# Giving the outputs of the gated-delta recurrence a bank each from the working ring, and the freed bank to the dense products, in a decoder-trunk kernel on eight cores

## What was changed

The result of each recurrence tile (`o`) takes a bank of ring R of its own, and a copy of one tile (128 x 128) by ScalarE follows it, where one copy of four tiles (128 x 512) stood. Bank 7 joins ring D as its fourth bank, for the dense products of units 0 to 9; from unit 10 on ring D has three banks again, as bank 7 then serves the Mamba-2 results. The scheduler's model of the rings is changed to that, and so the order of all engines is made anew. One more order is added on ScalarE: the `lnk` of a unit comes after the `vt` copies of the unit before.

```
+WIDE_U, WIDE = 9, []
+def banks_of(rings, ring, step):
+    return rings[ring] + (1 if ring == 'D' and step[1] <= WIDE_U else 0)
...
         self.nodes[eng, step] = (us, rank, after, ring, until, table)
+        if ring == 'D' and step[1] <= WIDE_U:
+            WIDE.append(until)
...
-                    h = held[ring]
-                    if len(h) >= self.rings[ring]:
-                        e = h[-self.rings[ring]]
+                    b, h = held[ring]
+                    b = b if b < banks_of(self.rings, ring, k[1]) else 0
+                    if b in h:
+                        e = h[b]
...
         w = [(A, ('ktq', u, 2 * a + 1, 1)), (A, ('ktq', u, 2 * a, 1))]
+        if u:
+            w += [(A, ('vt', u - 1, 2 * a)), (A, ('vt', u - 1, 2 * a + 1))]
         p.add(A, ('lnk', u, a), 0.6, r, w, table='exp')
...
                 if t % 4 == 0 and (u or t == 12):
-                    w.append((A, ('obc', u, 2) if t == 12 else ('obc', u - 1, 3)))
-                p.add(P, ('o', u, t), 0.5, r + 5, w)
+                    w.append((P, ('tr', u, 2) if t == 12 else ('tr', u - 1, 3)))
+                p.add(P, ('o', u, t), 0.5, r + 5, w, 'R', (A, ('obc', u, t)))
...
-                w = [(P, ('o', u, 4 * tg + 3))]
-                if pv[0] >= 0:
-                    w.append((P, ('tr', *pv)))
-                p.add(A, ('obc', u, tg), 0.6, r + 4, w)
-                p.add(A, ('fq', u, tg, 0), 0.49, r + 15, [(A, ('obc', u, tg))])
-                p.add(A, ('fq', u, tg, 1), 0.49, r + 15, [(A, ('fq', u, tg, 0))])
+                for t in range(4 * tg, 4 * tg + 4):
+                    w = [(P, ('o', u, t))]
+                    if t % 4 == 0 and pv[0] >= 0:
+                        w.append((P, ('tr', *pv)))
+                    p.add(A, ('obc', u, t), 0.25, r + 4, w)
+                p.add(A, ('fq', u, tg, 0), 0.49, r + 15, [(A, ('obc', u, 4 * tg + 1))])
+                p.add(A, ('fq', u, tg, 1), 0.49, r + 15, [(A, ('fq', u, tg, 0)), (A, ('obc', u, 4 * tg + 3))])
...
-            w += [(A, ('obc', 7, 3)), (V, ('up', 7, 15))]
+            w += [(V, ('up', 7, 15))]
+            if t == 9:
+                w += WIDE
...
-    PSD = Ring([b[:, :] for b in PB_[0:3]])
+    PSD = Ring([PB_[i][:, :] for i in (0, 1, 2, 7)])
...
         def o(u, t):
+            b = bank(PSR, 'o', u, t)
             if t % 4 == 0:
-                if t == 12:
-                    pe.wait_ge(*C.at('obc', u, 2))
-                elif u > 0:
-                    pe.wait_ge(*C.at('obc', u - 1, 3))
                 pe.wait_ge(*C.at('qd', u, t // 4))
             pe.wait_ge(*C.at('x', u, t))
-            ob = tl(OB, t % 4)
+            ob = tl(b, 0)
...
-        def obc(u, tg):
-            act.wait_ge(*C.at('ps', 'o', u, 4 * tg + 3))
+        def obc(u, t):
+            act.wait_ge(*C.at('ps', 'o', u, t))
...
-            done(act.copy(MIXG, OB), 'obc', u, tg)
+            done(act.copy(tl(MIXG, t % 4), tl(PSR.of('o', u, t), 0)), 'obc', u, t)
+            C.same(('o', u, t), ('obc', u, t))
```

More of the change, by code:

```diff
@@ L127, in forward @@
         nodes, done, free, table = self.nodes, {}, {}, None
-        held = {r: [] for r in self.rings}
+        held = {r: [0, {}] for r in self.rings}
         left = {k: len(n[2]) for k, n in nodes.items()}
@@ L154, in forward @@
             if ring:
-                held[ring].append(until)
+                b = held[ring][0]
+                b = b if b < banks_of(self.rings, ring, k[1]) else 0
+                held[ring][1][b] = until
+                held[ring][0] = b + 1
             if tab:
@@ L932, in __init__, with take @@
         self.banks, self.held, self.n, self.where = banks, [None] * len(banks), 0, {}
-    def take(self, *what):
-        k = self.n % len(self.banks)
-        self.n += 1
+    def take(self, *what, banks=None):
+        k = self.n if self.n < (banks or len(self.banks)) else 0
+        self.n = k + 1
         before, self.held[k] = self.held[k], what
@@ L1295, in pe_prog, with bank @@
     def pe_prog(pe):
-        def bank(ring, *what):
-            b, held = ring.take(*what)
+        def bank(ring, *what, banks=None):
+            b, held = ring.take(*what, banks=banks)
             if held is not None:
@@ L1300, in bank, with dbanks @@
             return b
+        def dbanks(u):
+            return banks_of({'D': 3}, 'D', ('fm', u))
         def put(ins, *what):
@@ L1367, in fm @@
                     pe.wait_ge(*C.at('hT', last, 1))
-                b = bank(PSD, 'fm', u, j, c)
+                b = bank(PSD, 'fm', u, j, c, banks=dbanks(u))
             else:
@@ L1381, in fs @@
                 pe.wait_ge(*C.at('hT', 16, 1))
-            b = bank(PSD, 'fs', u, j)
+            b = bank(PSD, 'fs', u, j, banks=dbanks(u))
             for kc in range(16):
@@ L1389, in ft @@
             n = FMN[u, j]
-            b = bank(PSD, 'cst', n)
+            b = bank(PSD, 'cst', n, banks=dbanks(u))
             pe.wait_ge(*C.at('lstp', n))
@@ L1400, in z @@
                     pe.wait_ge(*C.at('w', kw))
-                b = bank(PSD, 'z', u, k, q)
+                b = bank(PSD, 'z', u, k, q, banks=dbanks(u))
             else:
@@ L1582, in y @@
             if u == 9 and t < 10:
-                pe.wait_ge(*C.at('obc', 7, 3))
                 pe.wait_ge(*C.at('S', 7, 15))
+                if i:
+                    pe.wait_ge(*C.at(*PSD.held[3]))
             elif t < 10:
@@ L2087, in wt @@
             done(act.copy(tl(PBM, tg, 512), PSR.of('wt', u, tg)), 'wt', u, tg)
-        def obc(u, tg):
-            act.wait_ge(*C.at('ps', 'o', u, 4 * tg + 3))
-            if tg == 3:
+        def obc(u, t):
+            act.wait_ge(*C.at('ps', 'o', u, t))
+            if t == 12:
                 act.wait_ge(*C.at('ps', 'tr', u, 2))
-            elif u > 0:
+            elif t == 8 and u > 0:
                 act.wait_ge(*C.at('ps', 'tr', u - 1, 3))
-            else:
+            elif t == 8:
                 act.wait_ge(*C.at('grow_out', 1))
                 act.wait_ge(*C.at('xwc', 1))
-            done(act.copy(MIXG, OB), 'obc', u, tg)
+            done(act.copy(tl(MIXG, t % 4), tl(PSR.of('o', u, t), 0)), 'obc', u, t)
+            C.same(('o', u, t), ('obc', u, t))
         def fq(u, tg, i):
-            act.wait_ge(*C.at('obc', u, tg))
+            act.wait_ge(*C.at('obc', u, 4 * tg + 2 * i + 1))
             for k in (2 * i, 2 * i + 1):
```

## The program it belongs to

```
proj = rmsnorm(x) @ w_in                      # the "dense products" of the kernel
q, k, v = silu(causal_conv(proj columns))     # 4 taps
...                                           # triangular solve in each chunk: u, w; qk, q_dec, k_dec
def step(S, inp):
    v_new = u_i - w_i @ S
    o     = q_dec_i @ S + qk_i @ v_new        # the recurrence's result for one chunk
    S     = S * g_last_i + k_dec_i^T @ v_new
o = rmsnorm(o) * silu(z)                      # z: another dense product
mix = concat([o, y_ssm]);  x = x + mix @ w_out
x = x + (silu(h2 @ w_gate) * (h2 @ w_up)) @ w_down
```

## The kernel as it stood

| what | value |
|---|---|
| median of the timed runs | 2826.5 us |
| the profiled execution's own time | 2821.41 us |
| its span (slowest core) | 2819.9 us |
| spans of the eight cores | 2791.8 to 2819.9 us |
| TensorE busy | 2605.0 us (92%) |
| VectorE busy | 1426.0 us (51%) |
| ScalarE busy | 899.8 us (32%) |
| GpSimd busy | 397.3 us (14%) |
| granted TensorE clock, by core | 0.953 to 0.957 |
| share of the chain that ended last: TensorE, VectorE, DMA | 80%, 6%, 5% |

### Its profile

How to read it: one execution, slowest core, us unless ns; L and a number is a source line. 1 busy time by engine, 2 the same in 40 slices (tenths; PEclk the granted TensorE clock), 3 DMA queues, 4 the chain that set the end, 5 groups by cost and what they waited for, 6 DMA issues and landing times.

```text
span 2819.9 us, 56970 instructions; the slowest of 8 cores (2791.8 to 2819.9 us)
## 1 busy us (share of the span) xinstructions
PE 2605.0 (92%) x19219; PEld 1741.3 (62%) x19219; DVE 1426.0 (51%) x3070; ACT 899.8 (32%) x2359; POOL 397.3 (14%) x343
## 2 busy tenths in 40 slices
PE   5789989999999989898688899999999999999997
PEld 3568877887887867677555645544544445444543
DVE  4666656666666557767554424244324431443135
ACT  5754645556555444534421202100000000000004
POOL 3112111111111111201022100110111011101102
PEclk8899999999999999999677899999999999999999
DMA  9544334344344365634575874836864586458643
GB/s 207 145 91 78 58 69 77 60 79 77 64 76 79 43 69 49 74 48 71 117 206 152 200 160 83 124 39 70 90 75 39 68 90 75 41 65 90 75 45 135
DMA packets 517029, 250.42 MB, mean 89 GB/s; under 512 B 364265, under 2 KB 488069, under 8 KB 513034
## 3 DMA queue, kind: packets, MB, share of 16 engines
q0 software_dynamic: 307152, 105.00, 34.7%
q1 hardware_dynamic: 209454, 140.73, 20.5%
q10 hardware_dynamic: 144, 1.05, 0.1%
HBM read 302.02 MB, written 49.71 MB: 125 GB/s over the span
## 4 chain that ended last, share of the span: by engine, by line
PE 80%; DVE 6%; DMA 5%; issue 3%; ACT 3%; SPq 1%; POOL 1%; DVEq 0%; ACTq 0%; POOLq 0%
PE pb L1372 13%; PE pb L1816 12%; PE pb L1812 12%; PE pb L1825 12%; PE pb L1324 5%; PE pb L1791 4%; PE pb L1406 4%; PE pb L1314 3%; PE pb L1308 2%; PE pb L1680 1%; DMA w<-w_in 1%; PE pb L1648 1%; PE pb L1536 1%; PE pb L1542 1%; SPq L3201 1%
## 5 line engine op out<-in xcount | busy, mean ns | idle before, releaser
L1372 PE MATMUL pb<-hT,w 128*128 128x348 bf16 (+1 forms) x2976 | 515.5, 322 | 38.6 <-DVE K L2370 13.6
L1372 PEld LDWEIGHTS pb<-hT,w 128*128 128x128 bf16 x2976 | 291.5, 101 | 186.6 <-issue 44.2
L2367 DVE TENSOR_TENSOR fft<-sil,pb 128x512 bf16<-128x512 f32 x132 | 73.1, 554 | 605.8 <-PE pb L1816 605.8
L1816 PE MATMUL pb<-h2t,wu 128*128 128x512 bf16 (+1 forms) x2112 | 364.7, 326 | 0.0
L1812 PE MATMUL pb<-h2t,wg 128*128 128x512 bf16 (+1 forms) x2112 | 364.7, 326 | 0.0
L2341 ACT ACTIVATE sil<-pb 128x512 f32<-128x512 f32 x132 | 64.7, 490 | 928.9 <-PE pb L1812 928.9
L1825 PE MATMUL pb<-wd,fft 128*128 128x512 bf16 x1584 | 344.0, 379 | 0.9 <-DVE x L2367 0.9
L2367 DVE TENSOR_TENSOR x<-x,pb 128x512 f32<-128x512 f32 x396 | 269.7, 687 | 70.3 <-PE pb L1825 69.8
L1812 PEld LDWEIGHTS pb<-h2t,wg 128*128 128x128 bf16 x2112 | 179.4, 98 | 168.2
L1816 PEld LDWEIGHTS pb<-h2t,wu 128*128 128x128 bf16 x2112 | 178.9, 98 | 166.1
L1825 PEld LDWEIGHTS pb<-wd,fft 128*128 128x128 bf16 x1584 | 154.3, 98 | 185.7 <-issue 1.8
(11 more groups left out here) (394 smaller groups left out, 3837.6 us busy)
## 6 DMA issues: line engine op xcount, KB each, us to landing
w<-w_in POOLq DMA_DIRECT2D x52, 512.0 KB, 7.4
wg<-w_gate POOLq DMA_DIRECT2D x44, 512.0 KB, 7.4
wu<-w_up POOLq DMA_DIRECT2D x44, 512.0 KB, 10.6
wd<-w_down POOLq DMA_DIRECT2D x11, 2048.0 KB, 22.0
xs<-xin SPq DMA_DIRECT2D x17, 1024.0 KB, 7.2
xs<-xin SPq DMA_DIRECT2D x36, 256.0 KB, 3.2
y<-yb SPq DMA_DIRECT2D x9, 1024.0 KB, 4.2
gbc<-GRd SPq DMA_DIRECT2D x32, 256.0 KB, 3.5
```

The lines of the kernel that those rows point to most:

```text
L1372: ins = pe.matmul(b[:, 0:n + 4], W3[:, kc, :], hT3[:, kc, t0:t0 + n + 4], start=(kc == 0), stop=(kc == 15))
L1816: ins = pe.matmul(b[:, 0:n], wu[:, kc, :], H2T3[:, kc, t0:t0 + n], start=(kc == 0), stop=(kc == 15))
L2367: done(dve.tensor_tensor(out, a, b, op), *what)
```

## Expected

TensorE was taken as the bound in the DeltaNet units, so a bank could only fill its holes. The sum was 2826.5 - 10 - 5 + 4, about 2815 us, with 2796 to 2833 us in 8 of 10 cases.

## Measured

The edit saved 1.6% of the run time.

The changed kernel takes 2780.7 us (median of four runs, 2772.6 to 2786.9) against 2826.6 us before: a ratio of 0.9836, 95% interval 0.9801 to 0.9872, or 46 us less. The forecast was 2815 us, 2796 to 2833 us. Runs in which the cores of one die had a lower clock throughout are left out of all comparisons.

What follows compares the result with a forecast made beforehand.

Steps and rivals of the forecast that it cites:

- the new order only as a risk: Outputs in a ring of three put ScalarE's queue between TensorE and the solve: 32 us, 2858 us; over 2% slower 0.02.
- this term: DeltaNet units: 18.5 us wait for the recurrence's operand on VectorE; dense work running ahead fills part, 5 us gained.
- The bank's own term: DeltaNet units, 300 to 1150 us: dense products and small transposes wait 10.2 and 3.4 us for taps; 10 us gained.
- The ceiling: DeltaNet units, 141 to 987 us: at most, all estimated 37 us of TensorE holes close, 2790 us; over 2% faster 0.02.
- the three stretches: Three profile stretches of 141 us in the DeltaNet units, with 18.3 us of TensorE idle time, mean 6.1 us each.
- The 64 small copies: ScalarE: 64 copies of one tile for 16 of four add 8.6 us, not on the path by itself.
- The feared queueing in ring R: Ring R: 64 more takers of its three banks, some holding up the solve; 4 us lost.

## Looking back

### Why the prediction was wrong

The direction was right, the size was not: 11 us were forecast and 46 us came, and the measured 2780.7 us lies below the range.

**The main cause of the 46 us, of some 25 of them, is that the kernel before had an unlucky order; each of three other orders of the same work, without the fourth bank, was better. Some 16 us are the change itself.** With nothing but an order constraint added on ScalarE, the kernel took 0.9875 of the time before (0.9825 to 0.9925), and the mean span of the cores in the profiled execution fell by 24 us. With one constant of the scheduler changed instead, the same work in the same banks had mean spans of 2777.0 and 2789.5 us. (The constraint is part of the change, but as neutral constants do nearly as much, its gain is taken as that of a new order and not its own.) The three other orders together average 2783.9 us, 25 us below the 2809.3 us of the kernel before. From there to the changed kernel's 2767.5 us it is 16 us, which agrees with the bank measured alone: with tile-wise results and one fixed order of all engines, the mean span was 2794.8 us with three banks in ring D and 2781.2 us with four, 13.6 us less. (In the time of the slowest core it was about 8 us, 2796.7 and 2804.6 us, from three and two runs.) So of a gain of 41.8 us in the mean span some 25 us are the order and some 16 us the change's own effect.

The timed runs divide the 46 us much the same: the three other orders took 0.9875, 0.9896 and 0.9968 of the time before, 0.9913 on average, which is 25 us, though the third alone can't be told from no gain by that (0.9933 to 1.0003); its mean span is 2789.2 us over ten executions, where the kernel before has 2805.1 us over fourteen on the same chip. The stage up to the first Mamba-2 product, in which the change acts, divides alike: 1032.1 us before, 1009.3, 1011.3 and 1006.6 us in the three other orders, 998.5 us after, so 23 us for the order and 10.6 us for the rest, and the bank at a fixed order took 10.8 us there (1026.6 to 1015.8 us).

The split is still an estimate from few orders: the changed kernel under three values of the scheduler's constant (0.10, 0.12, 0.09) has 2767.5, 2784.1 and 2755.2 us, so an order's luck is as large as the change's own effect, and at the constant 0.12 the changed kernel was not faster at all (2784.1 us, and 2777.0 us without the change, in an order that let ScalarE overwrite a scale still in use).

**Step that failed first: the kernel before was taken as the yardstick, and the new order only as a risk.** The prediction let the order enter once, as a way to be slower, and its sum has no term for it; it was worth some 25 us. But a sign was at hand: TensorE waited 18.5 us for the recurrence's operand between 300 and 1150 us, and the plan could lay other work there whatever the banks were. Of this term the prediction took 5 us. Averaged over the cores, the recurrence waited 27.5 us for its two operands before and 9.8 us after, 17.7 us less; in the three other orders without the bank it waited 21.6, 18.2 and 15.4 us. So a third to two thirds of it went with another order alone, and the bank at a fixed order left it as it was (14.1 and 14.2 us). Whether the rest is the tile-wise results or again the order is not shown.

**The bank's own term had the right mechanism, but not by the sum that was made.** 10 us were forecast, as the dense products' waits for a bank taken out whole. At a fixed order the bank was worth 10.8 us in the stage up to the first Mamba-2 product. Yet the dense products' waits there fell by 20.4 us (41.1 to 20.7 us) and TensorE's idle time by 7.2 us, as other small products waited longer: a wait that is taken out comes back in large part as another one. So that 10 us came near is in part luck. The place was off too: between the kernel before and the changed one these waits hardly moved from 208 to 1032 us (12.4 and 9.4 us); they fell ahead of that, from 26.3 to 10.6 us (some 4 us of either are waits at the very start, for other things than a bank), where the prediction did not look.

**The ceiling was too low, because idle time was counted at its own length.** The prediction took 37 us of idle time, extrapolated from the three stretches 282 to 423 and 705 to 987 us, as all that could be gained, and 2790 us as the best case. Up to the first Mamba-2 product, TensorE in fact idled 103 us before and 79 us after, averaged over the cores; the 24 us that closed are less than 37. But busy time fell by 9.6 us with them, and the Mamba-2 stage, which the prediction left out, was 7.1 us shorter. (It took 367 to 378 us in four kernels without tile-wise results and 355 to 372 us in six with them, whatever the banks, so part of that may be the change's and part the order's.) The largest hole that comes from ring D, 11.63 us at 183 us, lay ahead of the stretches that were read. VectorE's copy that frees the bank stood there behind a run of small operations of the triangular solve. The Trainium skill says the same of the queue ("PSUM — Partial Sum Buffer", section "Engine vs sequencer instructions": ScalarE, VectorE and GpSimd queues are strict FIFO); the timeline agrees, with TensorE idle from 171.5 to 183.15 us and the freeing copy at 182.32 us.

The busy time went with the clock: around that hole the granted clock was 1.00 up to 171 us, 0.63 in the hole and 0.50 (1.2 GHz) in the 4 us after it, and from the first recurrence product to the first Mamba-2 product it rose from 0.975 to 0.990 in the mean of the cores. The Trainium skill's page "TensorE: Matmul & The Clock Gate", section "What's actually happening", has the clock gate open or close by how busy the array has been; these rows agree.

**What held.** The 64 small copies cost ScalarE what was estimated, 64 x 0.266 - 16 x 0.585 = 7.7 us, off the path. The feared queueing in ring R, for which the sum had 4 us, hardly showed: no idle time stands before the recurrence's output products after the change, and with tile-wise results and three banks the kernel was no slower than before (2802.3 and 2806.8 us). Whether the tiles cost a few us against a like order stays open: that kernel's mean span, 2794.8 us, is 11 us above the average of the three other orders without tiles, and its stage up to the first Mamba-2 product, 1026.6 us, is 15 to 20 us longer than theirs, but under the 1032.1 us of the kernel before; an order alone makes as much. Where the banks pay, in the first two units or in the later ones, stays open too: with the fourth bank for units 0 and 1 alone the kernel took 0.982 (0.9772 to 0.9867), but in yet another order.

### What to carry to other kernels

When a scheduler writes the order, every edit makes a new order, and that alone moved this kernel by 20 to 32 us in the mean span, and by 0.3% to 1.3% in time. Time two or three neutral variants of the scheduler's constants for both kernels before a gain of that size is put down to the edit, and measure a resource by holding the order fixed: here the ring of four ran with the order made for three. Don't count a removed wait as gained time; add up all idle time of the bound engine. And look at the whole span for holes of the bound engine, the start too; what ends them is often a short freeing copy behind a long run of other work in an in-order queue.

### What was not expected of the hardware

After 11.63 us without work TensorE's granted clock stood at 0.50 for the next 4 us, and the holes that went took 9.6 us of busy time with them: here an idle microsecond cost about 1.4 us (33.5 us of stage for 24.0 us of idle time). In the three other orders it was 1.3 to 1.8 us (22.8 us of stage for 17.9, 20.8 for 11.9, 25.5 for 14.1), so this is a rough figure.

One VectorE operation of 128x64 elements took 3.21 us where the same form takes 0.26 us elsewhere. It ran over two GpSimd operations and ended 0.14 us after them.
